# Three small TensorE jobs of a state-space branch gathered at the head of each turn of the gate projections

### Which function is being tuned?

```python
proj = h @ w_in
q, k, v, qi, ki, wi, u, ga, gb = jnp.split(proj, _split_points(), axis=-1)
...
bu = jnp.einsum('gpc,btgc->btgp', b_bar, uf.astype(jnp.complex64))
bu = bu.at[:, 0].add(lam_bar[None] * x0)
_, xs = lax.associative_scan(_lin_combine, (decay, bu), axis=1)
y = jnp.real(jnp.einsum('gcp,btgp->btgc', c, xs)) + d_skip... * uf
...
z = jax.nn.gelu(s5_y).astype(x.dtype)
glu_a, glu_g = jnp.split(z @ w_glu, 2, axis=-1)
y_b = glu_a * jax.nn.sigmoid(glu_g)
merged = jax.nn.sigmoid(ga) * y_a + jax.nn.sigmoid(gb) * y_b
x = x + merged @ w_out
```

### What was edited?

TensorE runs `chunk_inputs(it)`, `s5_outputs(it - 1)` and `lag_kernels(it)` one after another at the head of turn `it`; before, the three stood ahead of chunk 0, ahead of chunk 1, and (for the next turn) ahead of chunk 6. The last turn's `s5_outputs` goes from ahead of chunk 7 to ahead of chunk 5, and its GELU on ScalarE from behind `hi(c, 7)` to ahead of it. The lag kernels use another PSUM bank. On ScalarE `lags` and `gelu` follow the store of the gates, ahead of `hi(c, 3)`. SyncE sends the lag kernels out one chunk later. On VectorE the extra top-k round of turn 1 goes ahead of the evacuation of the turn's first group.

```diff
@@ SyncE
-                    if q == 4:
+                    if q == 5:
                         lags_out(it)
@@ TensorE, lag_kernels
                 if it:
                     pe.wait_ge(sem("tk_ready"), it)
+                    pe.wait_ge(sem("scs_ready"), 1)
+                else:
+                    pe.wait_ge(sem("ft_ready"), 1)
...
-                            mm = pe.matmul(aux[r, 2, T:T + P], blam[:, i, step, :], ...
+                            mm = pe.matmul(aux[r, 3, 0:P], blam[:, i, step, :], ...
...
-                            mm = pe.matmul(aux[r, 2, T:T + 32], ident[:, r], ddiag[:, it, :], start=False, stop=True)
+                            mm = pe.matmul(aux[r, 3, 0:32], ident[:, r], ddiag[:, it, :], start=False, stop=True)
...
             index_scores(0, 0, range(8), P)
-            pe.wait_ge(sem("ft_ready"), 1)
             pe.wait_ge(sem("tk_ready"), 1)
@@ TensorE, gates
-                ahead = (lambda: s5_outputs(it - 1),) if it else ()
-                more = it < N_GATE - 1
-                group(1, 6 + it, c, KD, hhi, hlo, before={0: (lambda: chunk_inputs(it),), 1: ahead})
-                group(0, 7 + it, c + 4, KD, hhi, hlo, before={2: (lambda: lag_kernels(it + 1),)} if more else {3: (lambda: s5_outputs(it),)})
+                small = (lambda: chunk_inputs(it),)
+                if it:
+                    small += (lambda: s5_outputs(it - 1), lambda: lag_kernels(it))
+                group(1, 6 + it, c, KD, hhi, hlo, before={0: small})
+                group(0, 7 + it, c + 4, KD, hhi, hlo, before={1: (lambda: s5_outputs(it),)} if it == N_GATE - 1 else {})
@@ ScalarE, lags
-                act.activation(tk[:, :], aux[:, 2, T:T + P], ACT.Copy).then_inc(sem("tk_ready"), 1)
+                act.activation(tk[:, :], aux[:, 3, 0:P], ACT.Copy).then_inc(sem("tk_ready"), 1)
@@ ScalarE, gates
                 hi(c, 2)
                 if it:
                     store_gates(0, 7 + it, 4 * it - 2)
+                    lags(it)
+                    gelu(it - 1)
                 hi(c, 3)
-                if it:
-                    gelu(it - 1)
                 hi(c, 4)
-                hi(c, 5)
                 if it and more:
                     newest_in(it + 1)
                     newest_out(it + 1)
+                hi(c, 5)
+                hi(c, 6)
                 if not more:
+                    gelu(it)
                     act.wait_ge(sem("xs_ready"), 2 * N_GATE - 2)
...
-                hi(c, 6)
                 hi(c, 7)
-                if more:
-                    lags(it + 1)
-                else:
-                    gelu(it)
                 store_gates(1, 7 + it, 4 * it)
@@ VectorE, gates
-                gate_evac(1, 6 + it, c + 4, first)
                 if it == 1:
                     top_max(False)
                     top_out(False)
+                gate_evac(1, 6 + it, c + 4, first)
                 lo(c, 5)
```

More of the change, by code:

```diff
@@ L531, in lag_kernels @@
                         if step < 2:
-                            mm = pe.matmul(aux[r, 2, T:T + P], blam[:, i, step, :], clam[it % 2][:, i, step, 0:LC, :].rearrange("p k h -> p (k h)"),
+                            mm = pe.matmul(aux[r, 3, 0:P], blam[:, i, step, :], clam[it % 2][:, i, step, 0:LC, :].rearrange("p k h -> p (k h)"),
                                            start=step == 0, stop=False)
                         else:
-                            mm = pe.matmul(aux[r, 2, T:T + 32], ident[:, r], ddiag[:, it, :], start=False, stop=True)
+                            mm = pe.matmul(aux[r, 3, 0:32], ident[:, r], ddiag[:, it, :], start=False, stop=True)
                 mm.then_inc(sem("lag_t"), 1)
```

### What does the profiler show before the change?

One profiled execution on the slowest core, in us unless ns is written; L12 is line 12 of the kernel. 1 busy time (PEld: TensorE's weight loads), 2 busy tenths in 40 slices (PEclk: granted clock), 3 DMA queues, 4 the chain that ended last, 5 costly groups with the idle time before them and its releaser, 6 DMA issues.

```text
span 1587.8 us, 35074 instructions
## 1 busy us (share of the span) xinstructions
PE 1555.5 (98%) x12784; PEld 1529.1 (96%) x12784; DVE 1026.1 (65%) x1477; ACT 729.3 (46%) x949; POOL 492.1 (31%) x603
## 2 busy tenths in 40 slices
PE   7999999999999999999999999999999999999997
PEld 7999999999889899999999999999999999999997
DVE  7545778888566667656777777776777664444441
ACT  6334344545466644344545454444545443333333
POOL 7992477888233300222211111111211110001100
PEclk9999999999999999999999999999999999999999
DMA  7876467656755576556455555545455575454542
GB/s 244 241 181 184 132 178 212 186 178 186 237 177 165 171 216 182 177 163 217 152 180 158 159 160 157 180 151 184 154 176 159 159 242 184 162 169 161 171 162 74
DMA packets 289912, 281.06 MB, mean 177 GB/s; under 512 B 29392, under 2 KB 283088, under 8 KB 289152
## 3 DMA queue, kind: packets, MB, share of 16 engines
q1 hardware_dynamic: 275664, 251.48, 52.3%
q10 hardware_dynamic: 12272, 21.08, 3.8%
q0 software_dynamic: 1888, 7.27, 1.2%
HBM read 266.60 MB, written 13.16 MB: 176 GB/s over the span
## 4 chain that ended last, share of the span: by engine, by line
PE 93%; DVE 2%; ACT 2%; DMA 1%; issue 1%; POOL 0%; ACTq 0%; SPq 0%; DVEq 0%; POOLq 0%
PE banks L485 30%; PE banks L486 29%; PE banks L487 29%; DVE wlo L1051 1%; PE banks L493 1%; DMA raw<-in_w_in 1%; ACT whi L758 1%; DMA raw<-in_w_attn_proj 1%; PE banks L598 1%; PE banks L612 1%; PE banks L668 0%; PE banks L633 0%; PE banks L681 0%; PE banks L532 0%; DVE sqk L1075 0%
## 5 line engine op out<-in xcount | busy, mean ns | idle before, releaser
L1051 DVE TENSOR_TENSOR wlo<-raw,whi 128x1024 fp32r<-128x1024 f32 x444 | 559.8, 1274 | 305.6 <-ACT whi L758 299.9
L758 ACT ACTIVATE whi<-raw 128x1024 fp32r<-128x1024 f32 x444 | 461.5, 1051 | 500.2 <-PE banks L487 457.2
L485 PE MATMUL banks<-h_hi,whi 128*128 128x288 f32 x1408 | 417.7, 297 | 0.1
L487 PE MATMUL banks<-h_hi,wlo 128*128 128x288 f32 x1408 | 415.0, 295 | 0.0
L486 PE MATMUL banks<-h_lo,whi 128*128 128x288 f32 x1408 | 414.3, 294 | 0.0
L485 PE MATMUL banks<-hhi,whi 128*128 128x288 f32 (+1 forms) x912 | 274.4, 301 | 15.7 <-DVE wlo L1051 15.2
L486 PE MATMUL banks<-hlo,whi 128*128 128x288 f32 (+1 forms) x912 | 270.7, 297 | 0.0
L487 PE MATMUL banks<-hhi,wlo 128*128 128x288 f32 (+1 forms) x912 | 270.6, 297 | 0.0
L485 PEld LDWEIGHTS banks<-h_hi,whi 128*128 128x128 f32 x1408 | 264.4, 188 | 0.3 <-issue 0.3
L487 PEld LDWEIGHTS banks<-h_hi,wlo 128*128 128x128 f32 x1408 | 264.3, 188 | 0.0
L486 PEld LDWEIGHTS banks<-h_lo,whi 128*128 128x128 f32 x1408 | 263.9, 187 | 0.1
(11 more groups left out here) (316 smaller groups left out, 2285.5 us busy)
## 6 DMA issues: line engine op xcount, KB each, us to landing
raw<-in_w_up SPq DMA_DIRECT2D x352, 256.0 KB, 3.4
raw<-in_w_in SPq DMA_DIRECT2D x224, 256.0 KB, 3.2
raw<-in_w_down SPq DMA_DIRECT2D x176, 256.0 KB, 2.9
raw<-in_w_glu SPq DMA_DIRECT2D x64, 256.0 KB, 3.0
raw<-in_w_out SPq DMA_DIRECT2D x64, 256.0 KB, 3.3
raw<-in_w_attn_proj SPq DMA_DIRECT2D x32, 256.0 KB, 4.3
scratch_gates<-gt ACTq DMA_DIRECT2D x16, 288.0 KB, 3.1
xt<-in_x_t ACTq DMA_DIRECT2D x4, 576.0 KB, 7.5
```

The lines of the kernel that those rows point to most:

```text
L485: pe.matmul(out, h, xh[:, kt, :], start=kt == 0, stop=False)
L487: mm = pe.matmul(out, lo, xh[:, kt, :], start=False, stop=kt == nk - 1)
L758: act.activation(whi[:, s, :, 0:cols], raw[:, s, :, 0:cols], ACT.Copy).then_inc(hi_ready, 1)
L1051: dve.tensor_tensor(wlo[:, s, :, 0:cols], raw[:, s, :, 0:cols], whi[:, s, :, 0:cols], ALU.subtract).then_inc(lo_ready, 1)
```

### How fast was the old version?

| what | value |
|---|---|
| time, median of 3 runs | 1589.46 us (1588.77 to 1590.71) |
| the profiled execution's own time | 1589.59 us |
| its span in the profile | 1587.8 us |
| TensorE matmuls busy | 1555.5 us (98%) |
| TensorE weight loads busy | 1529.1 us (96%) |
| VectorE busy | 1026.1 us (65%) |
| ScalarE busy | 729.3 us (46%) |
| GpSimd busy | 492.1 us (31%) |
| share of TensorE in the chain that ended last | 93% |
| gate turns in the span | from 188.3 to 425.9 us |

### What was predicted before the run?

TensorE was taken to bound the gate turns, so all gain comes from seams and gaps: 2.1 + 1.5 + 3.4 + 1.4 = 8.4 us less, so 1581.0 us, range 1578.0 to 1584.5 us.

### Faster or slower?

New time over old: 0.9970, so close to no change.

The changed kernel takes 1584.63 us (median of 11 runs, 1582.44 to 1588.38) beside 1590.43 us (11 runs, 1588.50 to 1592.69) for the kernel before on the same chip. The ratio is 0.9970 with a 95% interval of 0.9962 to 0.9978. By the ratio that is about 4.8 us faster (3.5 to 6.0); the two medians differ by 5.8 us and the spans of the two profiled executions by 4.7 us. Its profiled execution took 1584.90 us with a span of 1583.1 us. TensorE's matmuls are busy for 1552.9 us (98%), weight loads for 1529.8 us (97%), VectorE for 1026.8 us (65%), ScalarE for 730.5 us (46%), GpSimd for 486.1 us (31%); TensorE's share of the chain that ended last is 89%.

A forecast was written before the change was run, and what follows sets the result against it.

The forecast's parts named there:

- Seams: Turns 1 to 7: two places each where small work interrupts big matmuls go, 14 at 0.15 us, gaining 2.1 us.
- the switch from one small shape to the next: Between TensorE's small jobs at each head: should cost part of the about 0.19 us lost per interruption, hence 0.15 us each.
- The top-k round: Turn 1: moved into VectorE's 2.52 us idle time ahead of the evacuation, it removes TensorE's idle time, gaining 1.5 us.
- Behind the last turn: First GLU chunks and softmax: outputs two chunks earlier bring the softmax some 4 us earlier, gaining 3.4 us idle, 1.4 us clock.
- 1.4 us of the clock: After the last turn, TensorE granted 0.93 of its clock: 1.4 us comes back if the lower clock follows idle time.
- The feared loss: Heads of seven turns: late scan outputs or lag kernels make TensorE wait some 2 us each, near 1595 us; slower: chance 0.03.

### Why was the prediction wrong?

The forecast was 8.4 us less, 1581.0 us with a range from 1578.0 to 1584.5; measured were 1584.63 us, 4.8 us less by the ratio of 0.9970. The main cause of the gain is that TensorE's three small jobs stand together at the head of each turn: with them there, and the other two moves (the earlier last outputs, and the top-k round) undone, the kernel took 1586.73 us, ratio 0.9976, which is 3.8 us (2.2 to 5.4 by the interval) of the 4.8 us gained. The main cause of what is missing is one DMA. With the last turn's S5 outputs two chunks earlier, TensorE waited 3.1 us for the first softmax; with the 2304 KB load of gates held back to the end of the last gate chunk this wait was 0.2 us and the kernel took 1580.76 us, ratio 0.9946.

**Seams: right in kind, sized too small.** A seam is a place where small matmuls interrupt the large ones. The forecast took 14 of them away at 0.15 us each, 2.1 us in all, two in each of turns 1 to 7. The 14 are right, but turns 0 and 7 lose one each. Turns 4 and 6, which lose two and have no waits, became 0.43 and 0.42 us shorter, so a seam costs 0.21 us and the 14 give 3.0 us. With the S5 outputs and the lag kernels one chunk behind the head, one seam more, these turns became 0.17 us longer. The step that was mis-sized is the switch from one small shape to the next, for which the forecast had taken something off: the trace shows no gap there. The Trainium skill, in "TensorEngine Tiling (Array Packing)", section Key Properties, says that a change of tiling mode drains TensorE. The trace agrees for the way from 128x128 weights into the small ones and back (0.23 us from start to start instead of 0.13), and shows no such gap between the 64x64 and the 128x32 matmuls.

**The top-k round: right in its turn, with a part given back.** Ahead of turn 1's evacuation instead of behind it, the round was to take away 1.5 us of idle time. Turn 1 became 2.20 us shorter, of which 0.43 are its seams, so 1.8 us; with the round alone put back that turn took 1.4 us more, and turn 2 gave 0.3 back, since there the changed kernel is idle for 0.2 us (29.45 against 29.25 us busy). By the timed runs the round put back cost 0.3 us (ratio 0.9972 against 0.9970), too little to tell from nothing.

**Not forecast: turns 3 and 5.** They had been 0.4 us longer than their neighbours, with TensorE idle 0.15 us in each; both are now at 29.1 us. They stay there with the other two moves undone, so this too comes with the jobs at the head. TensorE had waited there for VectorE's low part behind the evacuation, which took 2.50 us; in the changed kernel it takes 2.15 and 2.12 us and comes in time. Why it is shorter was not isolated. That the place of the small jobs bears on it through the order of ScalarE's and VectorE's work is likely: with outputs and lag kernels one chunk later, turns 1 and 3 took 1.1 us more.

**Behind the last turn: wrong, and this is the step that failed.** Forecast were 3.4 us of idle time and 1.4 us of the clock; the stretch from the first scores of the first attention unit to those of the second went from 23.02 to 22.80 us. The forecast looked at the engines alone: high and low parts of the first GLU chunks earlier (true: ready 3.3 us before TensorE asked for them, at 418.8 against 422.1 us, and the 1.0 us wait went), hence the softmax earlier. It left out who else waits for the last S5 outputs. GpSimd's load of the stored gates does; it moved with them, from 2.7 to 7.7 us ahead of the first scores, and so ahead of GLU chunks 2 and 3. Chunk 2 landed in 10.6 us, its high part stands ahead of the exponentials on ScalarE, and the wait for the softmax became 3.1 us, with the lower clock behind it. Three runs show it. With that load held back, the high part began at 423.00 instead of 426.18 us, the wait fell to 0.2 us, and the stretch took 18.02 us at full clock: 5.0 us less than before the change, where 4.8 had been forecast for the place. With the weight loads sent out 1.65 us earlier, but still behind the gates, the kernel took 1584.31 us, ratio 0.9969, and the wait was 3.2 us. With the last outputs and GELU back in their old places it took 1583.42 us, ratio 0.9965: their move is worth nothing on top of the rest.

On two loads in flight, the Trainium skill, "DMA: Bandwidth & Descriptors", section Queues, rings and completion order, says that each DMA engine takes packets from its queue rows in turn. The trace agrees as far as it goes: the gates' load, issued by GpSimd, and the weights, issued by SyncE, were in flight together and landed at 424.4 and about 426.1 us, with the engines' busy share at 1.01 to 1.09 and 374 to 393 GB/s. In which order their packets went it does not show.

**The rest of the program** took 1.05 us more in the profile (1139.89 against 1138.84 us), 0.7 of it as idle time where the GLU chunks hand over to the projection. That place differs by about 2 us between the profiles here, and what makes it differ was not isolated.

**The feared loss** had been that the scan's outputs or the lag kernels come late at each head and TensorE waits some 2 us in seven turns. They came in time: turns 1 to 6 ran at 29.03 to 29.45 us.

### What carries over to other kernels?

When a signal comes earlier, list everything that waits for it, and above all the large DMAs: a load that nobody needs for another 150 us can, a few microseconds earlier, fill the DMA engines just ahead of a weight load that is needed soon. Small matmuls of other shapes between large ones cost about 0.2 us for each interruption here, so group them at one place, provided the engines that feed the next chunks in order still get through. And where two waits stand one behind the other, moving the first may only uncover the second: look at what the second one itself depends on before adding up both.

### What did the runs show of the hardware?

- The lower clock did not follow from the wait alone. In the kernel before, a wait of 2.48 us ahead of the transposes of the softmax was followed by matmuls 0.24 us apart instead of 0.13 for some 3 us: twice the step, so the 1.2 GHz level instead of 2.4, and the stretch of 23.02 us had 0.93 of the clock. With the last outputs back in their old places TensorE had the same waits of 1.0 and 2.5 us, and its profile shows no fall at all:

```profile
420.70:442.23 21.53, 18.04 (x156) 16.07 (x155) 13.85 (x23) 15.70 (x29) 4.20 (x7) 1.00 0.87 295
```

  That stretch took 21.5 us against 23.0, so the clock is worth about 1.5 us here. In the profiles of the four other kernels with a wait of 2.4 to 3.2 us at this place, the one before among them, the stretch had 0.92 or 0.93 of the clock. The Trainium skill, "TensorE: Matmul & The Clock Gate", section What's actually happening, says of the start of a kernel that how many matmuls run slow varies between runs of the same kernel. The traces here show a like variation in the middle of a program: the executions of two kernels with equal waits at this place differ.
- A load issued 1.65 us earlier into engines that another load of 2304 KB already filled took 11.73 us instead of 10.56 us and landed only 0.5 us earlier, 0.1 us if counted from the first scores.
